# Two-layer decoder trunk: fewer convolution taps on TensorE, memory rows turned inside the last expert, and two tiles folded by VectorE

### What is the reference?

```python
for i in range(2):
    h = x @ w_in[i]
    if i == 0:
        mix = stick_breaking_attention(q, k, v)            # split from h
    else:
        hc = a * sigmoid(g)                                # split from h, 1024 channels
        y = depthwise_conv(pad(hc, 30), conv_w)            # 31 taps, one filter per channel
        mix = silu(layer_norm(y + conv_b))
    mem_out = memory_attention(mq, mem, mem_wkv[i])        # keys and values from mem @ mem_wkv[i]
    x = layer_norm(ALPHA * x + concat(mix, mem_out) @ w_o[i])
    # top 2 of 16 experts; each: (silu(x @ w1) * (x @ w3)) @ w2, weighted and summed by token
    x = layer_norm(ALPHA * x + moe(x))
```

### What does the change do?

TensorE's taps for the first seven tiles go from 14, 12, 14, 12, ... to 12, 10, 12, 10, ...; VectorE takes the 14 taps that are left. The memory rows of layer 1 are loaded before the overflow branch and turned in two halves between the steps of expert 15; ScalarE copies them out ahead of the branch. In expert 14 and 15 the hidden rows are cast ahead of one weight chunk, and VectorE's last low part (`low(CA + 7)`) comes behind its hidden low part. In layer 1, VectorE adds tiles 0 and 1 from PSUM, as it did for all tiles of layer 0. In the output projection two turned tiles are copied out one weight slice later, and tile 2's normalization is ended before tile 3's begins.

```diff
-PE_TAPS = [14, 12] * (D // P // 2 - 1) + [14, 17]
+PE_TAPS = [12, 10] * (D // P // 2 - 1) + [12, 17]
...
+        def folded(layer, t):
+            return layer == 0 or t < 2
...
             for layer in range(2):
                 if layer == 1:
-                    load(BASE_MEM, ring_rows(BASE_MEM), mem[0]...)
...
                 moe_loads(layer)
+                if layer == 0:
+                    load(BASE_MEM, ring_rows(BASE_MEM), mem[0]...)
                 overflow(layer)
...
# ScalarE, experts 14 and 15
                 s = E - 2
+                hidden_high(0, s)
                 high(CA + 3, s)
-                hidden_high(0, s)
...
                 a.copy(last_slots, ps[:, 7, :]).then_inc(last_a, 1)
+                if layer == 0:
+                    act.wait_ge(mt_mm, 2 * MT + 4)
+                    act.wait_ge(chunks_used, BASE_MEM)
+                    act.nop().then_inc(chunks_used, 1)
                 out_rows(1, E - 1)
+                if layer == 0:
+                    memory_of_layer_1()
...
# ScalarE, output projection
-                    if st in (TURN_AFTER, TURN_AFTER + 1):
-                        xT_half(layer, st - TURN_AFTER)
+                    if st in (TURN_AFTER + 1, TURN_AFTER + 2):
+                        xT_half(layer, st - TURN_AFTER - 1)
...
# VectorE, output projection
                 wo_low(layer, TURN_AFTER)
+                wo_low(layer, TURN_AFTER + 1)
                 xT_half(layer, 0)
-                wo_low(layer, TURN_AFTER + 1)
+                wo_low(layer, TURN_AFTER + 2)
                 xT_half(layer, 1)
-                wo_low(layer, first + 8)
                 wo_low(layer, first + 9)
...
-                norm_last(2 * layer, 2)
-                norm_last(2 * layer, 3)
+                    norm_last(2 * layer, t)
...
# VectorE, experts 14 and 15
                 s = E - 2
-                low(CA + 3, s)
                 hidden_low(0, s)
-                for q in range(CA + 4, CA + 8):
+                for q in range(CA + 3, CA + 7):
                     low(q, s)
                 activate(1, E - 1)
                 hidden_low(1, E - 1)
+                low(CA + 7, s)
...
# VectorE, the sum of layer 1
                     near(0)
                     near(1)
+                    fold(0)
                     near(2)
+                    fold(1)
                     scaled(0)
...
# TensorE, expert 15
-                h_transpose(1, E - 1)
+                if layer == 0:
+                    memory_turn(0)
                 pe.wait_ge(last_v, TT * (layer + 1))
...
                 ins.then_inc(last_mm, 1)
+                h_transpose(1, E - 1)
+                if layer == 0:
+                    memory_turn(1)
                 second_product(1, E - 1, CA, E - 1)
...
-                    memory_turn()
                     last_output(0, 0)
...
# TensorE, last_output
-                    if layer == 1:
+                    if not folded(layer, t):
                         t_.matmul(bank, ident[:, :], xrow[:, t, cols], start=True, stop=False)
```

More of the change, by code:

```diff
@@ L358, in expert_rows @@
             return view[bass.ds(e, 1)].rearrange("e p k n -> p (e k) n")
+        def folded(layer, t):
+            return layer == 0 or t < 2
         def added(layer, t):
-            if layer == 0:
+            if folded(layer, t):
                 return xrow[:, t, :]
@@ L430, in overflow @@
                 with sp.If(most_reg > CAP):
-                    sp.wait_ge(chunks_used, BASE_MOE[layer] + E * STEP)
+                    sp.wait_ge(chunks_used, BASE_MOE[layer] + E * STEP + (layer == 0))
                     with sp.Fori(0, (ROUNDS - 1) * E) as i:
@@ L449, in _ @@
                 if layer == 1:
-                    load(BASE_MEM, ring_rows(BASE_MEM), mem[0].rearrange("(t p) d -> p t d", p=P))
                     for j in range(N_KV):
@@ L470, in _ @@
                 moe_loads(layer)
+                if layer == 0:
+                    load(BASE_MEM, ring_rows(BASE_MEM), mem[0].rearrange("(t p) d -> p t d", p=P))
                 overflow(layer)
@@ L640, in added_stats @@
             def added_stats(layer, t):
-                if layer == 0:
-                    act.wait_ge(folded_v, t + 1)
+                if folded(layer, t):
+                    act.wait_ge(folded_v, TT * layer + t + 1)
                 else:
@@ L686, in memory_of_layer_1 @@
                     m, half = b // 2, b % 2
-                    act.wait_ge(*((mt_mm, 2 * MT + b + 1) if b < 2 * MT - 1 else (chunks_used, BASE_MEM + 1)))
+                    act.wait_ge(mt_mm, 2 * MT + b + 1)
                     a.copy((pT4 if half else probs)[:, :, m * P:(m + 1) * P], ps[:, b, :].rearrange("p (k n) -> p k n", k=4)).then_inc(mt_a, 1)
@@ L904, in _ @@
                 moe(layer)
-                if layer == 0:
-                    memory_of_layer_1()
                 for t in range(TT):
@@ L1388, in fold @@
                 def fold(t):
-                    bank = SUM_BANKS[0][t]
-                    dve.wait_ge(yg_v, 2 * t + 2)
-                    dve.wait_ge(sum_mm, t + 1)
+                    bank = SUM_BANKS[layer][t]
+                    dve.wait_ge(yg_v, 2 * TT * layer + 2 * t + 2)
+                    dve.wait_ge(sum_mm, TT * layer + t + 1)
                     v_.tensor_tensor(xrow[:, t, :], xrow[:, t, :], ps[:, bank:bank + 2, :].rearrange("p b n -> p (b n)"), ALU.add
@@ L1603, in _, with memory_turn @@
                 kv_product(j, lambda k, cols: memT[:, k, cols])
-            def memory_turn():
-                pe.wait_ge(landed[slot_of(BASE_MEM)], loaded(BASE_MEM))
+            def memory_turn(m):
+                if m == 0:
+                    pe.wait_ge(landed[slot_of(BASE_MEM)], loaded(BASE_MEM))
                 rows = ring_rows(BASE_MEM)
[L1609 to L1615, removed]
+                for b in range(2):
+                    for k in range(4):
+                        ins = t_.transpose(ps[:, 2 * m + b, k * P:(k + 1) * P], rows[:, m, (4 * b + k) * P:(4 * b + k + 1) * P], ident[:, :])
+                    ins.then_inc(mt_mm, 1)
             def split_matmuls(dst, hi, lo, moving_hi, moving_lo, first, last):
@@ L1909, in moe @@
                     pe.wait_ge(y_a, E + layer * E)
+                    pe.wait_ge(mt_a, MT + 2 * MT)
                     for i in range((ROUNDS - 1) * TABLES):
@@ L2002, in last_output @@
                     bank = ps[:, SUM_BANKS[layer][t] + half, :]
-                    if layer == 1:
+                    if not folded(layer, t):
                         t_.matmul(bank, ident[:, :], xrow[:, t, cols], start=True, stop=False)
-                    ins = t_.matmul(bank, last_slots[:, t * P:(t + 1) * P], yo[:, 1, cols], start=(layer == 0), stop=True)
+                    ins = t_.matmul(bank, last_slots[:, t * P:(t + 1) * P], yo[:, 1, cols], start=folded(layer, t), stop=True)
                 ins.then_inc(sum_mm, 1)
```

### What did one profiled run look like?

One profiled execution on the slowest core, in us unless ns is written; L12 is line 12 of the kernel. 1 busy time (PEld: TensorE's weight loads), 2 busy tenths in 40 slices (PEclk: granted clock), 3 DMA queues, 4 the chain that ended last, 5 costly groups with the idle time before them and its releaser, 6 DMA issues.

```text
span 1394.6 us, 16607 instructions
## 1 busy us (share of the span) xinstructions
PE 1284.8 (92%) x5915; PEld 999.9 (72%) x5915; DVE 987.5 (71%) x1042; ACT 785.8 (56%) x974; POOL 112.5 (8%) x153
## 2 busy tenths in 40 slices
PE   8999998798889999999889999998887999999986
PEld 7788876476567788888667778765665778888863
DVE  2335345565688888888674978777648988888876
ACT  3134334352447677777555656547343777777763
POOL 0011111100210000000120000000002000000012
PEclk9999999899899999999999999999989999999997
DMA  8411220100779999999950210110066999999965
GB/s 285 140 61 61 69 84 1 54 7 1 253 283 374 357 409 398 408 404 402 353 188 31 91 61 31 54 38 0 0 233 221 350 374 405 411 404 400 407 226 182
DMA packets 99218, 296.76 MB, mean 213 GB/s; under 512 B 6964, under 2 KB 33588, under 8 KB 99158
## 3 DMA queue, kind: packets, MB, share of 16 engines
q1 hardware_dynamic: 87638, 254.01, 48.7%
q0 software_dynamic: 6912, 25.17, 4.8%
q10 hardware_dynamic: 4608, 16.78, 3.0%
HBM read 272.87 MB, written 23.07 MB: 212 GB/s over the span
## 4 chain that ended last, share of the span: by engine, by line
PE 71%; DVE 17%; ACT 7%; issue 3%; DMA 1%; ACTq 1%; DVEq 0%; POOL 0%; SPq 0%; POOLq 0%
PE ps L1618 19%; PE ps L1620 18%; PE ps L1619 18%; DVE xl L1288 4%; DVE wl L1288 3%; ACT wh L774 2%; PE ps L1816 2%; ACT arena L762 2%; PE ps L1686 1%; DVE wl L1120 1%; PE ps L1674 1%; PE ps L1661 1%; PE ps L1565 1%; PE ps L1713 1%; DVE arena L1205 1%
## 5 line engine op out<-in xcount | busy, mean ns | idle before, releaser
L1288 DVE TENSOR_TENSOR xl<-ring,xh 128x2048 fp32r<-128x2048 f32 x128 | 292.4, 2285 | 11.4 <-ACT xh L774 11.2
L774 ACT CAST xh<-ring 128x2048 fp32r<-128x2048 f32 x128 | 244.0, 1909 | 28.1 <-PE ps L1620 25.4
L1288 DVE TENSOR_TENSOR wl<-ring,wh 128x2048 fp32r<-128x2048 f32 x64 | 146.6, 2291 | 62.6 <-ACT wh L774 61.3
L774 ACT CAST wh<-ring 128x2048 fp32r<-128x2048 f32 x64 | 122.2, 1910 | 65.1 <-PE ps L1620 48.8
L1618 PE MATMUL ps<-xh,xgTh 128*128 128x512 f32 x376 | 151.2, 402 | 7.6 <-DVE xl L1288 6.6
L1620 PE MATMUL ps<-xl,xgTh 128*128 128x512 f32 x376 | 147.8, 393 | 0.0
L1619 PE MATMUL ps<-xh,xgTl 128*128 128x512 f32 x376 | 147.2, 392 | 0.0
L1618 PE MATMUL ps<-xh,wh 128*128 128x512 f32 x288 | 114.4, 397 | 0.2 <-DVE mqT L1464 0.2
L1619 PE MATMUL ps<-xh,wl 128*128 128x512 f32 x288 | 112.2, 390 | 0.0
L1620 PE MATMUL ps<-xl,wh 128*128 128x512 f32 x288 | 112.2, 389 | 0.0
L1618 PE MATMUL ps<-wh,xh 128*128 128x256 f32 (+1 forms) x256 | 89.7, 351 | 21.1 <-DVE wl L1120 15.8
(11 more groups left out here) (269 smaller groups left out, 2689.0 us busy)
## 6 DMA issues: line engine op xcount, KB each, us to landing
ring<-in_l_moe_w_in SPq DMA_DIRECT2D x128, 1024.0 KB, 7.4
ring<-in_l_moe_w_out SPq DMA_DIRECT2D x64, 1024.0 KB, 7.2
ring<-in_l_w_in SPq DMA_DIRECT2D x22, 1024.0 KB, 5.2
near<-arena ACTq DMA_DIRECT2D x32, 512.0 KB, 6.7
ring<-in_l_w_o SPq DMA_DIRECT2D x10, 1024.0 KB, 4.8
ring<-in_l_mem_wkv SPq DMA_DIRECT2D x4, 1024.0 KB, 9.2
rows<-xrow SPq DMA_DIRECT2D x8, 512.0 KB, 9.6
xrow<-in_x SPq DMA_DIRECT2D x4, 512.0 KB, 5.1
```

Of the source, the lines that this page charges most:

```text
L774: a.copy(wq_h[q % 3], ring[:, slot_of(n), :]).then_inc(wq_a, 1)
L1288: v_.tensor_tensor(wq_l[q % 3], ring[:, slot_of(n), :], wq_h[q % 3].bitcast(F32), ALU.subtract).then_inc(chunks_used, 1)
```

### How long did it take before?

| what | us |
|---|---|
| median of 3 runs (range) | 1393.32 (1392.12 to 1396.0) |
| the profiled execution's own time | 1396.33 |
| its span in the profile | 1394.6 |
| TensorE matmul busy | 1284.8 (92%) |
| VectorE busy | 987.5 (71%) |
| ScalarE busy | 785.8 (56%) |
| convolution loop, 755 to 920: TensorE / VectorE busy | 165.0 / 131.1 of 165 |
| of it 815 to 835: TensorE / VectorE / ScalarE busy, TensorE clock | 20.00 / 17.84 / 10.46, 1.00 |
| layer boundary, 700 to 720: TensorE / VectorE busy, clock | 18.79 / 14.62, 0.91 |
| end, 1340 to 1394: TensorE / VectorE busy, clock | 36.73 / 35.34, 0.87 |

### Faster or slower?

New time over old: 0.9728, so faster.

The changed kernel takes 1355.65 us (median of 4 runs, 1353.85 to 1361.66) against 1394.66 us of the kernel before (4 runs): a ratio of 0.9728, 95% interval 0.9691 to 0.9764. The profiled execution has a span of 1353.1 us against 1394.6, 41.5 us less.

The account below looks back on a forecast made before the run. TensorE was taken to set the convolution's pace, with VectorE close but second. Gains of 9.5 + 5 + 4 + 1.5 = 20 us gave 1373.5 us, predicted as 1374 us, range 1366 to 1385 us.

Parts of the forecast that it names:

- The reordered output projection: 0 us.: Output projection: copying turned tiles out one weight slice later and ending tile 2's normalization first was counted as 0 us.
- The taps, 9.5 us forecast: Convolution: 42 matmuls leave TensorE, 10.1 us; VectorE, 91% busy, stays second, so 9.5 us were counted.
- The feared slowdown by VectorE: Convolution rival: VectorE runs late on odd tiles, TensorE waits, its clock falls; 1399 us, slower given 0.03.
- The layer boundary, 5 us forecast: Between layers: memory rows into idle time, one low part moved behind, second product earlier; 6 us, less gathers' hold, 5.
- the 3.54 us of turning the memory rows: Layer boundary: turning them behind the last product cost 3.54 us, which would go into idle time ahead of it.
- Experts 14 and 15, 4 + 1.5 us forecast: Expert 14's hidden low part about 2 us earlier per layer, 4 us; expert 15 of layer 1's moved low part, 1.5.
- Two additions on VectorE at the end, 0 us forecast: Kernel's end: four 0.86 us pieces leave TensorE, but it waits for VectorE's additions of some 1.2 us: 0 us.

### Why was the prediction wrong?

**The step that failed: "The reordered output projection: 0 us."** It was worth 19.5 us (18 to 22 by other pairs of runs), the main cause of the measured outcome beyond the forecast. With only the output projection put back to its old order, the changed kernel took 1375.16 us in place of 1355.65; with only the new order of the weight slices in the kernel before, that one took 1377.49 us in place of 1392.19. The old order made a circle of three engines: TensorE turned a tile and then needed a weight slice that ScalarE and VectorE had queued behind the copy of that very tile. Two times a layer TensorE stood for 2.5 us, and behind 7 of 16 such waits, in four traces, it ran its next matmuls at 1.2 GHz (6 in 2 us where 10 fit). ScalarE stood 5.83 us and VectorE 4.06 us ahead of that copy, each with its part of the slice next in its program, and neither took it first. That agrees with the Trainium skill, "PSUM — Partial Sum Buffer", section "Engine vs sequencer instructions", which states that the queues of ScalarE, VectorE and GpSimd are strict FIFO. The forecast had read the chain and windows of the boundary, the convolution and the end, but no wait of the projection, and took a reordering for neutral because no instruction went. The hint was on the page of the kernel before: of all groups of matmuls shown there, the one with the projection's products had by far the longest idle time before it, 21.1 us, 15.8 of them released by VectorE's weight slices:

```profile
L1618 PE MATMUL ps<-wh,xh 128*128 128x256 f32 (+1 forms) x256 | 89.7, 351 | 21.1 <-DVE wl L1120 15.8
```

**How the 19.5 us split.** The new order of slices alone gave 14.7 us by the medians (1377.49 against 1392.19 us) and 12.5 by the ratio. The eight traces say what is in it. From the statistics of tiles 0 and 1 to the residual's next addition, at full clock, the old order takes 29.7 us in layer 0 and 22.6 in layer 1, the new one 24.1 and 17.1: 11.1 us are the waits. Half clock behind the waits adds 0 to 3 us in layer 0 and 0 to 1.6 in layer 1. It is not a cause that stands by itself: with idle matmuls of TensorE that held the clock at 2.4 GHz through the waits, the kernel before took 1393.6 us, no less than without. Finishing tile 2's normalization before tile 3's makes the rest of the projection 2.3 us shorter in layer 0 and 1.5 in layer 1, as the mean of the traces with it against the mean of those without. Alone in the kernel before it gave 1390.62 against 1392.4 us, which is not told from nothing, so that part is read from traces and not shown by a run. The three parts come to 16.5 to 19.3 us, with a half clock of 1.6 to 4.4 us as the four traces in the old order have it.

**The taps, 9.5 us forecast: right.** The new numbers of taps alone gave 10.3 us by the ratio, 11.6 by the medians. The four traces with the old taps take 234.0 to 234.5 us from the first sum behind layer 0's experts to the mean behind the convolution, the four with the new ones 223.8 or 223.9: 10.3 us. That is the 42 matmuls that are gone, at 0.24 us. VectorE was busy for 142.6 of 162 us in that loop, 88%, and TensorE's only wait in it, 1.2 us at the last tile, stayed as it was. The feared slowdown by VectorE did not come.

**The layer boundary, 5 us forecast: mis-sized in its parts.** That the 3.54 us of turning the memory rows would shorten the path was wrong: with the turning put back behind the branch the changed kernel took 1356.96 us against 1355.65, and the first sum behind layer 0's experts began at 689.2 against 689.6, as VectorE's last gathered row came no earlier without the turning. What came earlier there was the end of expert 15, and then the gathers of the experts' rows set the time: from the first gather to VectorE's last row ahead of the sum went 15.4 us (673.01 to 688.40), where it had been 12.6 (688.61 to 701.16).

**Experts 14 and 15, 4 + 1.5 us forecast: the mechanism is seen, the size is open.** TensorE's wait for the hidden rows' low part fell from 2.8 to 0.6 us in both layers. Together with the boundary the forecast had 10.5 us. Two runs differ by just this code, and by the two additions below: the kernel before with the new taps alone, 1380.76 us, and the changed kernel with the old output projection, 1375.16 us. That is 5.6 us, half of the forecast. The stages with this code say more: routing to first sum in layer 0 and routing to the end in layer 1 average 332.8 and 349.4 us in the three traces that have it, 337.4 and 354.6 in the five that don't, 4.6 + 5.2 = 9.8 us. Which of the two is nearer isn't settled.

**Two additions on VectorE at the end, 0 us forecast: agrees.** From the last product to the last sum of TensorE are 15.8 us (1327.5 to 1343.3) against 15.3 before (1369.5 to 1384.8), though eight matmuls less are made: TensorE now waits for VectorE's rows of tiles 2 and 3, 2.25 and 1.27 us.

**The sum.** The runs form a ladder: 1392.4 us for the kernel before, 1380.76 with the new taps, 1375.16 with all but the output projection, 1355.65 with all. The steps are 11.6, 5.6 and 19.5 us; by the ratios 10.3, 5.2 and 22.4. Without the projection the change gains 17.0 us (15.5 by the ratio) where 20 were forecast: 1375.16 us lies inside the forecast range, with the taps somewhat over and the boundary and experts under their terms, so the nearness to the predicted 1374 us is in part luck. (The forecast's own sum, 1393.3 less 20, is 1373.3 and not 1373.5 us; nothing hangs on it.)

### What carries over to other kernels?

When a change reorders the queue of an in-order engine, ask what each instruction that moves was standing behind, and read the waits of the engine that needs its result. A bad order is one where the copy of A's output stands ahead of the input that A needs next: put one more input ahead of the copy, at no cost in work. Before a stage is called neutral, look up its idle time and releasers; and before work is moved off a path, look what is ready at the same moment, as here the gathers were.

### What did the runs show of the hardware?

- The same 2.5 us waits of TensorE were followed by half clock in one execution (0.71 and 0.50 in 335 to 339) and by full clock through the stretch in another (1.00 in 328 to 346). The price of such a wait is a range, here 0 to 3 us more for two of them in layer 0.
- Idle matmuls that held the clock through these waits (22.6 us in place of 22.6 to 24.2 in layer 1, 29.7 in place of 29.7 to 32.7 in layer 0) did not make the kernel faster: 1393.6 us in the median of 10 runs, against 1392.19.
- The first gather of an expert's rows behind layer 0 held GpSimd for 2.90 us in the changed kernel and 0.94 us in the kernel before; behind layer 1 it took 2.58 and 2.59 us in the two. Why was not tried.
